# Tokens kept in their own order, a first norm tile by tile, and zero stores begun at a later load

**Profile.** The page is one execution under the profiler, slowest core; times in us unless marked ns, Lnnn a source line. Parts: engine busy times, 40 slices in busy tenths (PEclk is TensorE's granted clock), DMA queues, the critical chain, the costliest instruction groups (busy, mean ns, idle before and its releaser), DMA issues.

```text
span 750.9 us, 11852 instructions
## 1 busy us (share of the span) xinstructions
PE 673.5 (90%) x4923; PEld 412.1 (55%) x4923; DVE 226.1 (30%) x505; ACT 159.3 (21%) x330; POOL 151.2 (20%) x186
## 2 busy tenths in 40 slices
PE   0899999997999999999989999999999999999600
PEld 0656556564458888544477546566546654654400
DVE  0510099900034554232377101111101011110157
ACT  4202210201146675211221011010111001111042
POOL 5107840900033450031111100000100000000040
PEclk9999999998999999999998999999999999999955
DMA  9986860994039430074172899979999999994184
GB/s 249 385 271 128 242 225 1 347 332 175 1 122 390 190 115 2 0 292 184 65 301 70 282 358 326 383 275 400 380 390 392 417 360 412 407 410 176 45 288 131
DMA packets 50663, 186.17 MB, mean 248 GB/s; under 512 B 7152, under 2 KB 9577, under 8 KB 46384
## 3 DMA queue, kind: packets, MB, share of 16 engines
q1 hardware_dynamic: 43408, 163.18, 59.0%
q0 software_dynamic: 7088, 22.17, 9.0%
q10 hardware_dynamic: 112, 0.04, 0.0%
HBM read 163.13 MB, written 22.31 MB: 247 GB/s over the span
## 4 chain that ended last, share of the span: by engine, by line
PE 83%; DMA 6%; DVE 5%; SPq 2%; ACT 1%; issue 1%; POOL 1%; POOLq 0%; DVEq 0%; ACTq 0%
PE bank L1728 11%; PE bank L1735 10%; PE bank L1584 9%; PE bank L1465 7%; PE bank L1751 6%; PE bank L1760 5%; PE bank L1525 5%; PE bank L1412 4%; PE bank L1626 4%; DMA slots<-in_w_ada 3%; PE bank L1428 3%; PE bank L1743 3%; PE bank L1470 2%; PE bank L1715 2%; SPq L444 2%; DMA x<-in_x_prompt 2%
## 5 line engine op out<-in xcount | busy, mean ns | idle before, releaser
L1465 PE MATMUL bank<-ra,slots 128*128 128x512 f32 x192 | 83.3, 594 | 0.4 <-DVE ra L843 0.4
L1584 PE MATMUL bank<-slots,rc 128*128 128x512 f32 x160 | 69.9, 593 | 0.0
L1465 PEld LDWEIGHTS bank<-ra,slots 128*128 128x128 f32 x192 | 36.1, 190 | 45.6 <-issue 44.6
L1154 DVE TENSOR_TENSOR rc<-re,bank 128x256 f32<-128x256 f32 (+1 forms) x32 | 10.2, 359 | 160.8 <-PE bank L1735 88.5
L1353 POOL COPY gi<-ridx 128x1 uint32<-128x1 uint32 x18 | 3.6, 198 | 272.8 <-PE bank L1715 237.7
L1728 PE MATMUL bank<-rb,rc 128*128 128x512 f32 x128 | 56.2, 595 | 0.0
L858 DVE SCALAR_TENSOR_TENSOR re<-re,cwT 128x670 f32<-128x670 f32 x60 | 52.3, 945 | 0.0
L554 ACT ACTIVATE rb<-bank 128x512 f32<-128x512 f32 (+1 forms) x64 | 31.1, 525 | 94.7 <-PE bank L1465 49.6
L1584 PEld LDWEIGHTS bank<-slots,rc 128*128 128x128 f32 x160 | 29.9, 190 | 34.9 <-issue 34.9
L1735 PE MATMUL bank<-slots,rc 128*64 128x256 f32 x384 | 43.7, 382 | 0.0
L1241 POOL TENSOR_TENSOR mod<-mod,vecT 128x8 f32<-128x8 f32 (+1 forms) x8 | 19.6, 2455 | 117.9 <-ACT mod L554 117.9
(11 more groups left out here) (296 smaller groups left out, 989.2 us busy)
## 6 DMA issues: line engine op xcount, KB each, us to landing
slots<-in_w_ada SPq DMA_DIRECT2D x12, 2048.0 KB, 12.5
slots<-in_moe_w_gate SPq DMA_DIRECT2D x8, 2048.0 KB, 12.7
rb<-in_moe_w_gate SPq DMA_DIRECT2D x8, 2048.0 KB, 11.4
rb<-in_moe_w_up SPq DMA_DIRECT2D x8, 2048.0 KB, 14.5
rb<-in_moe_w_down SPq DMA_DIRECT2D x8, 2048.0 KB, 12.2
slots<-in_moe_w_up SPq DMA_DIRECT2D x8, 2048.0 KB, 14.5
slots<-in_moe_w_down SPq DMA_DIRECT2D x8, 2048.0 KB, 14.1
slots<-in_w_in SPq DMA_DIRECT2D x4, 2048.0 KB, 14.0
```

The source lines that it names most:

```text
L1465: ins = mm(b[:, :], w[:, k, m * P:(m + 1) * P], hT[:, k, 0:NLAT], start=k == 0, stop=k == KD - 1)
L1584: ins = mm(b[:, :], mT[:, k, i * P:(i + 1) * P], wo[k // 4][:, k % 4, 512 * hf:512 * hf + 512], start=k == 0, stop=k == KD - 1)
```

**Starting point.**

| | us |
|---|---|
| time, median of 3 runs | 751.68 (749.96 to 753.31) |
| profiled execution, its own time / its span | 752.79 / 750.9 |
| TensorE busy | 673.5 (90% of the span) |
| VectorE, ScalarE, GpSimd busy | 226.1, 159.3, 151.2 |
| chain that ended last: TensorE, DMA, VectorE, SyncE's queue | 83%, 6%, 5%, 2% |
| DMA in the first two of 40 slices (18.8 us each) | 249 and 385 GB/s |

**Computes.**

```python
sh1, sc1, g1, sh2, sc2, g2 = ada_modulation(c, w_ada, b_ada)       # silu(c) @ w_ada + b_ada, cut in six
h = rms_norm(x, norm1_g) * (1.0 + sc1) + sh1
q, k, v, u_pool, u_conv = input_projection(h, w_in)                # 1024 -> 2304
a = neighbourhood_attention(q, k, v, k_ctx, v_ctx, rpb)            # prompt tokens: plain softmax attention
m = concat([a, multiscale_pool(u_pool), conformer_conv(u_conv)])   # windows 2..16; depthwise conv of 31 taps
x = x + g1 * (m @ w_out)
h2 = rms_norm(x, norm2_g) * (1.0 + sc2) + sh2
x = x + g2 * grouped_moe(h2)                                       # 16 experts, 2 per token
y = rms_norm(x, final_g)
```

**Modification.** The latent tokens are loaded and stored in their own order, each tile a block of 128 following rows. The evictions that fill `hT` reorder them into column groups, and those of the attention's output into `mT` back again; those of pooling and convolution no longer reorder. An output projection of a latent tile needs all four attention tiles, starts with the pooling and convolution rows, and the first of them stands one step later. The first norm goes tile by tile over ScalarE and VectorE, with the first w_ada product between the transposes. Of the constants only the identity is loaded first, the others after the third weight load; the first piece of w_in comes in two parts. The zero stores stand ahead of load 15 (piece 10 of w_ada) in place of load 12 (piece 7).

```diff
@@ fill_plan
-    plan += [(("xT", i, h), "AD"[h]) for i in range(TT) for h in range(2)]
-    for j in (0, 2):
-        plan += [(("ada", j), "A"), (("adT", j), "A")]
+    turned = [(("xT", i, h), "AD"[h]) for i in range(TT) for h in range(2)]
+    plan += turned[0:6] + [(("ada", 0), "A")] + turned[6:] + [(("adT", 0), "A"), (("ada", 2), "A"), (("adT", 2), "A")]
@@ BESIDE
-          ... PAIRS + 4: ("wo", 0, 0)}
+          ... PAIRS + 5: ("wo", 0, 0)}
@@ build
-    def tile_rows(ap):
-        return ap.rearrange("(r i c) d -> i c r d", r=ROWS, i=TT - 1)
+    def by_columns(ap, i):
+        return ap.rearrange("p k (s r) -> p k r s", r=ROWS)[:, :, 2 * i:2 * i + 2]
+    def by_rows(ap, i):
+        return ap.rearrange("p m (r i c) -> p i m c r", r=ROWS, i=TT - 1)[:, i]
@@ sync
-        sp.dma_start(cst[:, :], t["consts"]).then_inc(S["cst_in"], 16)
+        sp.dma_start(cst[:, 0:P], t["consts"][:, 0:P]).then_inc(S["cst_in"], 16)
-                    sp.dma_start(x[:, i, :], tile_rows(t["x_sample"][0])[i]).then_inc(x_in[i], 16)
+                    sp.dma_start(x[:, i, :], t["x_sample"][0, i * P:(i + 1) * P]).then_inc(x_in[i], 16)
+            if n == 3:
+                sp.dma_start(cst[:, P:], t["consts"][:, P:]).then_inc(S["rest_in"], 16)
-            if n == 12:
+            if n == 15:
                 sp.wait_ge(S["zeros_ready"], 1)
...
+            if key == ("in", 3):
+                dst = slots[:, SLOT[n], :].rearrange("p (k n) -> p k n", k=KD)
+                sp.dma_start(dst[:, 0:2], src[:, 0:2]).then_inc(S["w3_in"], 16)
+                sp.dma_start(dst[:, 2:KD], src[:, 2:KD]).then_inc(w_slot[SLOT[n]], 16)
+                continue
-                sp.dma_start(tile_rows(t["y_sample"][0])[c], fy[:, c, 1, :]).then_inc(S["out_done"], 16)
+                sp.dma_start(t["y_sample"][0, c * P:(c + 1) * P], fy[:, c, 1, :]).then_inc(S["out_done"], 16)
@@ scalar
+        square(0)
         emptied(act, "vec")
...
+        root(0)
+        root(1)
+        square(2)
+        root(2)
+        xT(0)
+        square(4)
+        root(3)
+        root(4)
+        xT(1)
+        xT(2)
...
-        for j in (0, 2, 1, 3):
+        ada(0)
+        xT(3)
+        xT(4)
+        adT(0)
+        for j in (2, 1, 3):
             ada(j)
             adT(j)
...
-            evac(ungroup(mT[:, 4 + m, 0:NLAT]), group(b[:, :]), ACT.Identity, scale=V("pool_scale")[:, m:m + 1])
+            evac(mT[:, 4 + m, 0:NLAT], b[:, :], ACT.Identity, scale=V("pool_scale")[:, m:m + 1])
...
-            evac(mT[:, 0:4, i * P:(i + 1) * P], b[:, :].rearrange("p (m n) -> p m n", m=4))
+            b = b[:, :].rearrange("p (m n) -> p m n", m=4)
+            if i < TT - 1:
+                evac(by_rows(mT[:, 0:4, 0:NLAT], i), b.rearrange("p m (c r) -> p m c r", r=ROWS))
+            else:
+                evac(mT[:, 0:4, NLAT:NTOK], b)
 
         act.wait_ge(S["zeros_out"], 16 * 3)
         for i in range(STEPS):
...
@@ vector: squares of tiles 1 and 3, means, scaling and half the evictions, tile by tile
+        mean_of(0)
+        mean_of(1)
+        scaled(0)
+        scaled(1)
+        mean_of(2)
+        mean_of(3)
+        xT(0)
+        scaled(2)
+        mean_of(4)
+        xT(1)
+        scaled(3)
+        xT(2)
+        scaled(4)
+        xT(3)
+        xT(4)
@@ tensor
             for hf in range(2):
                 transposes(("xT", i, hf), ...)
-        for j in (0, 2):
-            ada(j)
-            adT(j)
+            if i == 2:
+                ada(0)
+        adT(0)
+        ada(2)
+        adT(2)
...
-        w3 = slot("in", 3).rearrange("p (k n) -> p k n", k=KD)
+        w3 = slots[:, SLOT[LOADNO["in", 3]], :].rearrange("p (k n) -> p k n", k=KD)
+        pe.wait_ge(S["w3_in"], 16)
...
         def project_out(i, hf):
...
-            if hf == 0:
-                emptied(pe, "aT", i)
             b = take("wo", i, hf)
-            for k in range(KD):
+            for k in (4, 5, 6, 7, 0, 1, 2, 3):
+                if hf == 0 and k == 0:
+                    emptied(pe, "aT", 3 if i < 4 else 4)
```

More of the change, by code:

```diff
@@ L184 @@
 BESIDE = {1: ("pw", 0), 2: ("pw", 1), 3: ("pwc",), 4: ("ada", 9), 5: ("adT", 9), 7: ("ada", 10), 8: ("adT", 10),
-          10: ("ada", 11), 11: ("adT", 11), 18: ("modT",), PAIRS: ("Sc", 0), PAIRS + 1: ("Sc", 1), PAIRS + 4: ("wo", 0, 0)}
+          10: ("ada", 11), 11: ("adT", 11), 18: ("modT",), PAIRS: ("Sc", 0), PAIRS + 1: ("Sc", 1), PAIRS + 5: ("wo", 0, 0)}
 PLAN = fill_plan()
@@ L309, in build @@
     rw = re[:, 5120:5440]
-    S = {n: sem(n) for n in """cst_in vec_in cw_in small_in poolw_in cachek_in cachev_in rpb_in rpad_out rwin_out raw_in bc_in bc2_in
+    S = {n: sem(n) for n in """cst_in rest_in w3_in vec_in cw_in small_in poolw_in cachek_in cachev_in rpb_in rpad_out rwin_out raw_in bc_in bc2_in
         psum_full evac_a evac_d cond_zero cond_ready ssq_ready ms_ready sqrt_ready xn_ready mod_ready h_ready h0_ready
@@ L565, in _, with xT, square, root @@
             o += rows
+        def xT(i):
+            b = filled(act, "xT", i, 0)
+            b = b[:, :].rearrange("p (k n) -> p k n", k=4)
+            if i < TT - 1:
+                evac(by_columns(hT[:, 0:4, 0:NLAT], i), b.rearrange("p k (r s) -> p k r s", r=2))
+            else:
+                evac(hT[:, 0:4, NLAT:NTOK], b)
+        def square(i):
+            act.wait_ge(x_in[i], 16)
+            if i:
+                act.wait_ge(S["ssq_ready"], i // 2)
+            sc.activation(junk, x[:, i, :], ACT.Square, accum_out=ss[:, 0, i:i + 1]).then_inc(S["ssq_ready"], 1)
+        def root(i):
+            act.wait_ge(S["ms_ready"], i + 1)
+            sc.activation(ss[:, 1, i:i + 1], ss[:, 0, i:i + 1], ACT.Sqrt).then_inc(S["sqrt_ready"], 1)
+        square(0)
         emptied(act, "vec")
@@ L675, in pw @@
             b = filled(act, "pw", m)
-            evac(ungroup(mT[:, 6 + m, 0:NLAT]), group(b[:, :]), ACT.Identity, bias=V("conv_pw_b")[:, m:m + 1])
+            evac(mT[:, 6 + m, 0:NLAT], b[:, :], ACT.Identity, bias=V("conv_pw_b")[:, m:m + 1])
         def pwc():
@@ L819, in _, with xT, mean_of, scaled @@
         evac(vecT[:, :], b[:, 0:NVEC])
[L821 to L827, removed]
-            v.tensor_scalar(xn[:, i % 2, :], x[:, i, :], ss[:, 2, i:i + 1], None, ALU.mult).then_inc(S["xn_ready"], 1)
[L829 to L833, removed]
+        def xT(i):
+            b = filled(dve, "xT", i, 1)
+            b = b[:, :].rearrange("p (k n) -> p k n", k=4)
+            if i < TT - 1:
+                evac(by_columns(hT[:, 4:8, 0:NLAT], i), b.rearrange("p k (r s) -> p k r s", r=2))
+            else:
+                evac(hT[:, 4:8, NLAT:NTOK], b)
+        def mean_of(i):
+            if i % 2:
+                dve.wait_ge(x_in[i], 16)
+                link(v.tensor_tensor_reduce(rc[:, 4 * LP:4 * LP + D], x[:, i, :], x[:, i, :], 1.0, 0.0, ALU.mult, ALU.add,
+                                            ss[:, 0, i:i + 1]))
+            else:
+                dve.wait_ge(S["ssq_ready"], i // 2 + 1)
+            v.tensor_scalar(ss[:, 0, i:i + 1], ss[:, 0, i:i + 1], 1.0 / D, EPS, ALU.mult, ALU.add).then_inc(S["ms_ready"], 1)
+        def scaled(i):
+            dve.wait_ge(S["sqrt_ready"], i + 1)
+            link(v.reciprocal(ss[:, 2, i:i + 1], ss[:, 1, i:i + 1]))
+            v.tensor_scalar(xn[:, i % 2, :], x[:, i, :], ss[:, 2, i:i + 1], None, ALU.mult).then_inc(S["xn_ready"], 1)
+        mean_of(0)
[13 more added lines that the diff above has]
+        xT(4)
         b = filled(dve, "cw")
@@ L956, in _ @@
         dve.wait_ge(S["small_in"], 16 * 3)
+        dve.wait_ge(S["rest_in"], 16)
         n = TT * NE
@@ L1278, in mean @@
                 link(g.tensor_scalar(df[p, m, b:b + w], src[p, m, a:a + w], K("invw")[p, m:m + 1], None, ALU.mult))
-        pool.wait_ge(S["cst_in"], 16)
+        pool.wait_ge(S["rest_in"], 16)
         link(g.tensor_tensor(s1[:, :, 1:LP], up[:, :, 0:LP - 1], up[:, :, 1:LP], ALU.add))
@@ L1487, in _ @@
         ada(1)
+        slot("in", 3)
         begin(2, range(4))
@@ L1513, in channel_sums @@
             give(ins)
+        pe.wait_ge(S["rest_in"], 16)
         pe.wait_ge(S["tap_done"], 2 * TAPS)
@@ L1579, in project_out @@
                 wo.extend(slot("out", j).rearrange("p (k n) -> p k n", k=4) for j in range(2))
-            if hf == 0:
-                emptied(pe, "aT", i)
             b = take("wo", i, hf)
-            for k in range(KD):
+            for k in (4, 5, 6, 7, 0, 1, 2, 3):
+                if hf == 0 and k == 0:
+                    emptied(pe, "aT", 3 if i < 4 else 4)
                 ins = mm(b[:, :], mT[:, k, i * P:(i + 1) * P], wo[k // 4][:, k % 4, 512 * hf:512 * hf + 512],
-                         start=k == 0, stop=k == KD - 1)
+                         start=k == 4, stop=k == 3)
             give(ins)
```

**Estimate beforehand.** The prediction took TensorE to bound the kernel nearly throughout. It summed 751.7 + 13.5 (later first exponential) + 1 (output projection) to 766, less two for a larger start gain: 764 us, range 757 to 769.

**Outcome.** The kernel now needs 2.2% more time.

| | us |
|---|---|
| time after, median of 4 runs | 768.08 (767.96 to 769.3) |
| time before, 4 runs on the same chip | 752.15 |
| ratio | 1.0219, 95% interval 1.0193 to 1.0245 |
| span of the profiled execution, after / before | 766.1 / 750.9 |
| TensorE busy after | 674.6 (88% of the span) |

The change makes the kernel 2.2% slower. TensorE's busy time hardly moved (673.5 before), so 14 of the 15.2 us that the span grew are idle time. The chain that ended last in the kernel after says where to look: the zero stores have entered it. Columns: start us, us, what.

The account below looks back on a forecast made before the run.

Parts of the forecast that it names:

- The start: Kernel start: first w_ada product done tile by tile hides under the loads, its transfers in at about 24.5 us; 6 us off.
- The wait at the eighth w_ada product (piece 7): Middle: TensorE's 4.84 us idle for piece 7 and the slow product behind it go once the zero stores move; 6.5 us off.
- The end of the stores: Before the softmax: zeros go out at about 205 behind piece 9, take 33 us as before, and land near 238.
- The first exponential: Softmax start: ScalarE waits for all zeros, then a 1.28 us table load; runs at about 239, 13.5 us later than before.
- TensorE's idle time: At the first softmax steps: TensorE idles some 20 us while ScalarE waits for the zero stores.
- That the restart at a low clock and the operations queued meanwhile about cancel: After TensorE's idle time at the softmax: slow restart and operations queued meanwhile offset each other, about no net time.
- The first output projection: End of the attention: now behind the fourth attention tile, it adds about 1 us.
- The allowance of 2 us for a larger gain at the start: Kernel start: a gain above the allowed 6 us takes two off the sum, 766 to 764 us.
- The strongest way to the other side: Before the first exponential: zeros drain before ScalarE asks, giving about 740 us; faster by over 0.5% had chance 0.06.

**Why the prediction was right.**

The prediction was slower, 764 us in a range of 757 to 769; measured were 768.08 us after and 752.15 before. The main cause is the one it named. The zero stores (9.25 MB) were moved in SyncE's list to a place behind a weight load whose slot comes free only when the value projection ends; SyncE issues in order, so they went out at 203.4 us and were in at 239.3, while ScalarE was ready for its first exponential at 211 and had to wait for them because they are read out of a buffer that the attention overwrites. ScalarE stood for 28.0 us and TensorE for 26.7. With the stores alone put back the kernel took 745.94 us, with them one weight load later than that (ahead of piece 8 of w_ada) 737.86, and the kernel before with nothing but the stores moved took 773.57.

Step by step:

- **The start, forecast 6 us, measured 7.5.** The first projection began 9.0 us earlier, and 1.5 of these went into a wait for the next piece of w_ada. The second w_ada product was forecast for 24.5 us by the transfer rates of the kernel before, 249 GB/s in its first slice; it waited for its weights and ran at 21.84, as the rate itself rose (below). How much the norm done tile by tile gave and how much the faster loads, no run took apart.
- **The wait at the eighth w_ada product (piece 7), forecast to give 6.5 us, gave 6.8.** The wait of 4.84 us and the low clock behind it both went.
- **The end of the stores, forecast near 238, measured 239.3.** The step went by the old stores' 33 us from first issue to last landing; they took 35.9 us, and 30 when they went out at 162 us. They stood between two weight loads each time; why they took longer was not tried.
- **The first exponential, forecast about 239, measured 239.33, by two errors that cancel.** The forecast put the 1.28 us table load behind the wait; ScalarE had done it at 210, during the idle time, which made up for the slower stores.
- **TensorE's idle time, forecast some 20 us, measured 26.7.** The forecast's own terms, 12.5 us earlier ahead of the wait and 13.5 later behind it, already made 26, as TensorE did not stand here in the kernel before; the 20 did not fit them, and the sum did not use it.
- **That the restart at a low clock and the operations queued meanwhile about cancel: this step failed.** Between the first transposes of the softmax and the next w_ada product TensorE fell a further 2.0 us behind, at a granted clock of 0.61, and nothing of it came back in the attention.
- **The first output projection, forecast 1 us, measured 2.6.** Without a projection ahead of it the fourth attention tile showed 0.73 us of VectorE's work, and the sixteen products after that gap took 8.39 us instead of 7.08. With the stores ahead of piece 8 of w_ada they took 7.03 behind the same gap, at a granted clock of 1.00 for 0.84, so the clock, not the new order of their operands, is the larger part. With the stores alone put back they took 8.44, so this clock does not follow the stores; what decided it stays open.
- **The allowance of 2 us for a larger gain at the start failed as well.** The start did gain 1.5 us more than assumed, but the stores took 2.9 us longer, so the allowance gave nothing; without it the forecast's own sum stood at 766. That the time stayed inside the range, 0.9 us from its upper end, is partly luck: the two steps on the clock and the output projection missed 3.6 us, and 1.9 us that the forecast did not have came back behind them.

The account closes: -7.5 - 6.8 + 26.8 (from 14.3 ahead to 12.6 behind) + 2.0 + 2.6 = 17.1 us at the second output projection, 15.2 at the end of the span. The 1.9 us that return in the routing and behind the experts were not tried by themselves; 1.3 return in the kernel before with the stores alone moved (21.9 behind at the output projection, 20.6 at the end), so most of it does not hang on the order of the tokens.

The strongest way to the other side, that the stores drain before ScalarE asks, would have needed 9.25 MB within 8 us (203.4 to 211.3). It is what happened when they were issued at 162 instead of 203: 737.86 us, near the 740 that was given for it.

The Trainium skill says in "DMA: Bandwidth & Descriptors", section "Queues, rings and completion order", that each DMA engine consumes a queue's descriptors in ring order. The trace is in line with it: with ScalarE's wait taken away by another source buffer, the last store landed at 239.4 us and the weight piece issued behind it at 246.9, and TensorE waited 22.7 us for it; that kernel took 763.27 us.

**What to carry to other kernels.**

A large transfer that nobody is in a hurry for is placed by two times: when the queue's order lets it start, and when the first of its dependants (the engine that reuses its source, and every load behind it) needs it to be over; the gap between the two must be longer than the transfer takes in the trace, here 30 to 36 us. Moving it "later" past a load that waits for a slot moves it by all of that wait, here 41 us for two places in a list. When a buffer hazard shows as the wait, look at what else stands behind the same transfer before giving it a buffer of its own: here that returned 4.8 of some 30 us.

**What the runs showed of the hardware.**

The tiles of x arrive faster when they are read in their own order. Both views below are for the stretch from 0.5 to 18 us in forty slices; of the kernel before first, then of the kernel after: busy share of the DMA engines in tenths, rate, and the loads of the four tiles, KB each and median us to landing.

```profile
DMA  0053689989899999999999999998999999999999
GB/s 0 0 69 62 124 313 460 374 355 303 162 247 220 225 254 243 220 256 246 264 225 254 226 237 256 227 272 206 253 244 194 246 262 297 310 340 407 389 389 384
...
x<-in_x_sample SPq DMA_DIRECT2D x4, 512.0 KB, 9.8
```

```profile
DMA  0017659999999999999999999999999999999999
GB/s 0 0 22 164 133 217 267 377 403 405 359 404 412 405 423 390 386 423 395 397 399 375 389 403 379 384 384 361 356 342 361 340 365 383 403 403 393 379 384 389
...
x<-in_x_sample SPq DMA_DIRECT2D x4, 512.0 KB, 5.3
```

From the sixth to the fifteenth microsecond the engines are busy 80% or more in both, but before, while rows of 4 KB were fetched that are neighbours in SBUF, in groups of eight, and lie 256 KB apart in HBM, they moved 162 to 272 GB/s; with 512 KB read in one piece, and the weights behind, they move 340 to 423. The busy share of the DMA engines did not show this difference in their rate. This is a comparison of two traces in which the constants' load differs too, and no run isolated the order of the rows. The Trainium skill, "DMA: Bandwidth & Descriptors", section "Latency and other measured facts", tells of copies that slow down when the row pitch in HBM is a large power of two (207 GB/s per direction at 512 KiB, 164 at 2 MiB, against 214 with a padded pitch). By these figures a pitch of 512 KiB costs little, with rows of 16 KiB; the trace shows the lower rate at a smaller pitch already, with rows of 4 KB, and the measurement decides for this kernel.

The long waits of TensorE in the middle of these kernels were each followed by work at the lower clock: after 4.84 us in the kernel before the 64 small products of a w_ada piece took 3.64 us instead of 1.95, at a granted clock of 0.50 (1.2 of 2.4 GHz), and after 22.68 us, with the zeros read from another buffer, the same 3.64 at the same clock. The price of such a wait was the wait and 1.6 us (after 4.15) to 2.7 us (after 22.68) behind it, against the same operations in a kernel that did not wait there. A gap does not always bring the lower clock: after 11.74 us at the start of the kernel before the granted clock was 1.00, and after the 0.73 us ahead of the first output projection it was 0.84 in the whole change and 1.00 with the stores ahead of piece 8.
